# First layer of the MLP's last tile ahead of the end of the tile in front, last squares on either engine, one scaling behind an addition

## The edit

Three edits. In the last quarter, in all tiles but the first, the square of the first layer may be done on ScalarE or on VectorE, as the scheduler chooses. The scaling of the last subtile but one also reads the second half of the last subtile, so it comes after the last addition to it. And the second layer's last piece of the tile in front of the last is taken out of the interleaving and recorded after it.

```diff
--- before.py
+++ after.py
@@ -1341,7 +1341,13 @@
                         A(r_[:, 0:w], p_[:, 0:w], AF.Relu, pk, rk)
                         if mb == 1:
                             flush()
-                        Vtt(a_.t[:, mb, 0:w], r_[:, 0:w], r_[:, 0:w], ALU.mult, rk, a_.k((mb * 512, w)))
+                        o = a_.t[:, mb, 0:w]
+                        if qd == 3 and t > 0:
+                            P.op(("act", "dve"), (lambda e: e.activation(out=o, in_=r_[:, 0:w], func=AF.Square),
+                                                  lambda e: e.tensor_tensor(out=o, in0=r_[:, 0:w], in1=r_[:, 0:w], op=ALU.mult)),
+                                 rk, a_.k((mb * 512, w)), cost=(0.19 + 0.00083 * w, 0.13 + 0.00109 * w))
+                        else:
+                            Vtt(o, r_[:, 0:w], r_[:, 0:w], ALU.mult, rk, a_.k((mb * 512, w)))
                         if t == NT - 1 and mb == 7:
                             done_w(2)
                     return (1.73 * w / 512, f)
@@ -1362,8 +1368,9 @@
                 sumsq(s, j_[:, :].bitcast(BF16), jk)
 
                 def whole():
+                    more = x1k(NS - 1, 1) if s == NS - 2 else []
                     Vstt(x1v(s), x1v(s), rstd[:, c:c + 1], fnw.t[:, :], ALU.mult, ALU.mult,
-                         x1k(s) + [("rstd", c)] + fnw.k(), x1k(s))
+                         x1k(s) + [("rstd", c)] + fnw.k() + more, x1k(s))
                     store(s)
                 late.append(whole)
 
@@ -1449,7 +1456,9 @@
                 run(w1_stage(*todo1.pop(0)))
                 while len(todo2) > len(todo1) + 1:
                     run(w2_stage(*todo2.pop(0)))
-            weave(w1_stage(*todo1.pop(0)), w2_stage(*todo2.pop(0)))
+            before = w2_stage(*todo2.pop(0))
+            weave(w1_stage(*todo1.pop(0)), before[:-1])
+            run(before[-1:])
             run(w2_stage(*todo2.pop(0)))
             assert not todo2
             flush()
```

## What the kernel has to compute

```python
def rmsnorm(x, w):
    xf = x.astype(jnp.float32)
    y = xf * lax.rsqrt(jnp.mean(xf * xf, axis=-1, keepdims=True) + EPS)
    return (y * w.astype(jnp.float32)).astype(x.dtype)

def reference(x, c, ...):
    ...
        # p = h @ w_in; GLA branch y_a, convolution branch y_b
        z = jax.nn.sigmoid(ga) * y_a + jax.nn.sigmoid(gb) * y_b
        x = x + gate1[:, None, :] * (z @ w_out[l])
        # D_MODEL = 1024, D_FF = 4096
        h2 = modulate(rmsnorm(x, norm2_w[l]), shift2, scale2)
        m = jnp.square(jax.nn.relu(h2 @ w_mlp1[l])) @ w_mlp2[l]
        x = x + gate2[:, None, :] * m
    return rmsnorm(x, final_norm_w)
```

## Baseline

| quantity | before |
|---|---|
| time, median of 3 runs (lowest to highest) | 1281.63 us (1280.64 to 1282.39) |
| the profiled execution's own time | 1279.36 us |
| its span on the slowest core (core 6) | 1277.7 us |
| spans of the even cores, of the odd cores | 1275.8 to 1277.7 us, 1247.5 to 1250.3 us |
| mean granted TensorE clock, core 6 | 0.982 |
| busy, core 6: TensorE, VectorE, ScalarE | 95%, 58%, 32% of the span |
| chain that ended last, share of TensorE | 92% |

### Profiler output for the unedited kernel

One profiled execution on the slowest core, in us unless ns is written; L12 is line 12 of the kernel. 1 busy time (PEld: TensorE's weight loads), 2 busy tenths in 40 slices (PEclk: granted clock), 3 DMA queues, 4 the chain that ended last, 5 costly groups with the idle time before them and its releaser, 6 DMA issues.

```text
span 1277.7 us, 19969 instructions; the slowest of 8 cores (1247.5 to 1277.7 us)
## 1 busy us (share of the span) xinstructions
PE 1219.8 (95%) x7036; PEld 651.3 (51%) x7036; DVE 739.7 (58%) x1230; ACT 403.1 (32%) x943; POOL 97.0 (8%) x150
## 2 busy tenths in 40 slices
PE   1599999999999999999999999999999999999996
PEld 1365665555555555555555545555445545544552
DVE  2547876776666543333333476766656656656885
ACT  2457776421111332111111255421121121122442
POOL 3003433400000000000000000000000000000000
PEclk8699999999999999999999999999999999999998
DMA  8930100533535411111122900032220330033222
GB/s 192 271 104 2 51 2 33 117 59 68 107 59 99 92 34 34 34 33 34 33 40 50 322 3 1 5 79 41 35 58 1 66 66 2 1 66 67 100 99 85
DMA packets 16025, 84.41 MB, mean 66 GB/s; under 512 B 2112, under 2 KB 2208, under 8 KB 10288
## 3 DMA queue, kind: packets, MB, share of 16 engines
q0 software_dynamic: 8784, 58.76, 23.1%
q1 hardware_dynamic: 6992, 24.03, 5.0%
q10 hardware_dynamic: 144, 0.26, 0.1%
HBM read 124.40 MB, written 8.91 MB: 104 GB/s over the span
## 4 chain that ended last, share of the span: by engine, by line
PE 92%; DMA 3%; DVE 2%; issue 1%; POOL 1%; ACT 1%; POOLq 0%; DVEq 0%; ACTq 0%
PE psf L478 90%; DMA wsl_a<-w_ada 2%; PE psf L488 2%; DMA wsl_a<-w_conv 1%; DVE S_a L445 0%; DVE Bt_a L471 0%; DVE tmp_a L430 0%; DVE scb_a L430 0%; POOL xb_a L556 0%; DVE x_a L430 0%; POOL wsl_a L522 0%; DVE hT_a L433 0%; ACT on_a L423 0%; POOL S_bf_a L439 0%; DVE wsl_a L460 0%
## 5 line engine op out<-in xcount | busy, mean ns | idle before, releaser
L478 PE MATMUL psf<-hT_a,wsl_a 128*128 128x384 bf16 (+1 forms) x3520 | 671.5, 347 | 1.1 <-DVE scb_a L430 0.5
L478 PEld LDWEIGHTS psf<-hT_a,wsl_a 128*128 128x128 bf16 x3520 | 343.3, 98 | 299.7 <-issue 5.3
L423 ACT ACTIVATE tmp_a<-psf 128x512 f32<-128x512 f32 (+1 forms) x280 | 149.0, 533 | 547.7 <-PE psf L478 536.1
L478 PE MATMUL psf<-wsl_a,aT_a 128*128 128x512 bf16 (+1 forms) x1096 | 240.0, 380 | 2.3 <-DVE aT_a L430 2.3
L478 PEld LDWEIGHTS psf<-wsl_a,aT_a 128*128 128x128 bf16 x1096 | 107.3, 98 | 130.1 <-issue 5.0
L430 DVE TENSOR_TENSOR aT_a<-tmp_a 128x384 bf16<-128x384 f32 (+1 forms) x160 | 97.0, 611 | 110.8 <-ACT tmp_a L423 106.4
L430 DVE TENSOR_TENSOR tmp_a<-tmp_a,psf 128x384 f32<-128x384 f32 (+1 forms) x80 | 48.6, 607 | 158.0 <-ACT tmp_a L423 158.0
L430 DVE TENSOR_TENSOR x_a<-x_a,tmp_a 128x512 f32<-128x512 f32 x171 | 117.8, 689 | 18.4 <-DVE tmp_a L430 3.7
L430 DVE TENSOR_TENSOR tmp_a<-psf,g2b_a 128x512 f32<-128x512 f32 (+1 forms) x137 | 94.0, 686 | 36.7 <-PE psf L478 36.2
L439 POOL TENSOR_SCALAR S_bf_a<-S_a,dec 128x256 bf16<-128x256 f32 x64 | 59.1, 941 | 140.7 <-DVE S_a L445 140.7
L478 PE MATMUL psf<-cbuT_a,wsl_a 128*128 128x384 bf16 (+1 forms) x320 | 65.4, 347 | 0.0
(11 more groups left out here) (139 smaller groups left out, 840.3 us busy)
## 6 DMA issues: line engine op xcount, KB each, us to landing
wsl_a<-w POOLq DMA_DIRECT2D x16, 1024.0 KB, 9.5
wsl_a<-w_ada POOLq DMA_DIRECT2D x12, 1024.0 KB, 11.1
x_a<-x_cur SPq DMA_DIRECT2D x17, 512.0 KB, 6.2
wsl_a<-w_merge POOLq DMA_DIRECT2D x8, 1024.0 KB, 8.2
out<-x_a SPq DMA_DIRECT2D x16, 512.0 KB, 2.6
wsl_a<-w_conv POOLq DMA_DIRECT2D x8, 768.0 KB, 7.1
xb_a<-x_cur SPq DMA_DIRECT2D x9, 512.0 KB, 4.5
xb_a<-x_cur POOLq DMA_DIRECT2D x8, 512.0 KB, 19.8
```

The source lines that it names most:

```text
L423: P.op("act", lambda e: e.activation(out=out, in_=in_, func=func, **kw), r, w, cost=0.19 + 0.00083 * size(in_) + (0.2 if "accum_out" in kw ...
L478: ins = e.matmul(out=o, lhsT=l, rhs=rh, start=st, stop=sp_)
```

## Timing with the edit

New time over old: 0.9965, so close to no change.

| | before | after |
|---|---|---|
| time, median (lowest to highest) | 1281.88 us (1280.54 to 1468.81, 6 runs) | 1276.21 us (1275.72 to 1278.41, 6 runs) |
| the profiled execution's own time | 1279.36 us | 1275.97 us |
| its span on the slowest core (core 6) | 1277.7 us | 1274.3 us |
| spans of the even cores | 1275.8 to 1277.7 us | 1271.7 to 1274.3 us |

The ratio is 0.9965, with a 95% interval of 0.9953 to 0.9977: about 4.5 us faster, 2.9 to 6.0 by the interval (the medians differ by 5.7). The 1468.81 us is a slow execution, left out of the ratio; in one of like length with the new order alone, 1469.28 us, the four cores of one die were granted 0.835 to 0.862.

The account below looks back on a forecast made before the run. TensorE was taken to bound the even cores until 1252.7 us. The last addition about 4.1 us earlier, less 0.5 us for the stores, gave -3.6 us: 1278.0 us, between 1275.8 and 1280.8; chances 0.74 faster, 0.21 same, 0.05 slower.

Parts of the forecast that it names:

- The idle TensorE: Before the last tile's second layer: a 3.62 us second-layer piece covers TensorE's 2.29 us wait for the last square.
- The clock behind the idle time: In the 4.80 us behind TensorE's pause: 0.64 granted instead of 1.00 costs some 1.7 us, 2.3 if all at 1.2 GHz.
- VectorE falls behind: In the last four second-layer subtiles: VectorE needs some 4.0 us each against TensorE's 3.62, lagging about half a us at each.
- the last scaling's new place: At VectorE's end: moving the scaling behind the last addition takes about 1.2 us off that chain, roughly paying for the lag.
- The squares: Last quarter's first-layer squares on ScalarE: help VectorE a little and move nothing else; no size given.
- The final stores: At the end: the store of the last subtile but one shares DMA engines with the two final stores; 0.5 us taken off.
- The other side: Last quarter: squares before ReLUs on ScalarE make TensorE wait, 2 us a gap, ending near 1284 us; chance of slower 0.05.

## Afterwards

### Why the prediction was right, and what each part was worth

The forecast was 1278.0 us, a gain of 3.6 us, and the kernel took 1276.21 us, 4.5 us less than before by the ratio of 0.9965 (0.9953 to 0.9977). The main cause is the new order of the end: recording the second-layer piece of the tile in front behind the last tile's first layer. With that edit alone the kernel took 1276.51 us. Counted from the first matmul of the last tile's first layer, its end came 3.5 us earlier, of the 3.9 us that the whole change gives.

- **The idle TensorE.** The prediction read 2.29 us of idle TensorE, in which it waited for the last square, and held that a second-layer piece of 3.62 us put in there would cover it. It did: the matmuls of the second layer now follow the first layer without a pause.
- **The clock behind the idle time.** The prediction took 1.7 us for the 4.80 us behind the pause, over which the mean granted clock was 0.64 (and up to 2.3 us, if all of it ran at 1.2 GHz, which was not so). It cost 1.69 us: with 14 matmuls whose result nothing reads (filler) put into the pause, the last second layer took 10.54 us instead of 12.23, though it started at the same moment, and the kernel's end came 1.7 us earlier with the rest of the order unchanged.
- **The parts of the gain.** Of the 3.9 us some 1.7 are the clock's. The end came at 44.2 us from that first matmul with filler and at 42.4 with the new order alone: these 1.8 us are the useful work in the pause and the scaling that the scheduler then puts behind the last addition, less VectorE's lag and the later landing of the final stores. No run parts them further. The last 0.4 are the squares', below. TensorE ended 4.13 us earlier, where 4 to 4.6 were forecast; 2.29 and 1.69 make 3.98 of it, and 0.15 isn't assigned.
- **VectorE falls behind.** The prediction held that VectorE would lag at the end and that the last scaling's new place, worth 1.2 us, would about pay for the lag. The last addition came 4.3 us earlier against a forecast of 4.1, but that it came so close is in part luck. With the new order alone it came only 3.7 us earlier: it ended 4.12 us behind TensorE, against 2.73 with the scaling moved on the old order, a lag of 1.39 us where the scaling's place had saved 1.0. The squares, which the prediction counted as nothing, gave 0.55 us back. And the edit that moves the scaling adds nothing: with the new order alone the scheduler put the scaling behind the last addition anyway. On the old order the edit made the last addition 1.0 us earlier and the end only 0.5.
- **The squares.** "Help VectorE a little and move nothing else" was the step that failed, by a small amount. Freed alone, on the old order, they made the end 0.3 us later; on the new order the last addition came 0.55 us earlier with them and the end 0.4 (42.0 against 42.4 us). They act through VectorE's list. Where they are freed it is shorter and ends ahead of the place where, in the four kernels without them, an addition waited 0.46 us for its product instead of 0.10; and scalings come to stand at other places between products and additions, which cost or saved some 0.2 us each.
- **The final stores.** The prediction took 0.5 us off because the store of the last subtile but one comes close to them. The step from their issue to the end of the span grew from 4.28 to 4.37 us to 4.75 to 4.83, by 0.4. About half of that goes with the edit that moves the scaling: without it, on the new order, the step was 4.56 to 4.64 us.
- **The other side.** The prediction's way to a slower kernel, TensorE waiting for a bank or for ScalarE in the last quarter because squares stand in front of ReLUs there, was not seen: from the last tile's first layer on TensorE shows no pause at all, and with the squares freed alone the ratio was 1.0001 (0.9991 to 1.0010).

The forecast time was 1.8 us too high. Some 0.3 us of that is the sum (3.9 in the trace against 3.6). The rest, 1.5 us, is no more than the time moves that the forecast was counted from: the kernel before took 1281.63 us as the median of its first three executions and 1279.62 as the median of 35 others. No trace assigns that difference.

### What to carry to other kernels

Price a pause of TensorE with the clock that falls behind it: here 2.29 us of idle time cost 3.98 us of TensorE on eleven of twelve cores. To close it, put independent work that has to be done anyway (one piece of the tile in front) between the producer of the last operand and its use; matmuls whose result nothing reads get the clock back but not the pause, 1.7 us instead of 3.5. Before adding a dependence to force an order, look at the order the scheduler comes to with the main edit alone: here it came to the same order, and the dependence cost a wait. And leave some distance between the last large store and the final ones, which took 0.4 us longer from issue to end where it was issued 0.93 us ahead of them instead of 2.65.

### What the runs showed of the hardware

- The same idle time doesn't always bring the clock down. Over the kernel before, the kernel with only the scaling moved and the kernel with only the squares freed, twelve even cores had an idle TensorE of 2.26 or 2.29 us at the same place; on eleven the matmuls behind it took 12.23 us or 12.22, on one 10.54, with 1.00 granted. A single core's trace would have shown either. The Trainium skill (TensorE: Matmul & The Clock Gate, "Part 1: The HAM clock gate (the "warmup" mystery)") says that the gate follows how busy TensorE has lately been. It also says, of a kernel's start, that the number of slow matmuls differs between runs of one kernel; the traces here show such a difference near a kernel's end, with 0.64 and 1.00 behind the same pause.
- An addition that reads the product directly in front of it on VectorE started 0.10 us after the product's end in most pairs; an operation that reads nothing of the one in front started 0.08 us before that one's recorded end (1257.35 behind 1256.74 and 0.69). So on a VectorE that sets the end, another operation between the two of a pair is worth some 0.2 us.
- One pair in each of four kernels showed 0.46 us instead of 0.10, on all sixteen even cores, always behind the 2618th instruction of VectorE in the trace, though the pair there belongs to another subtile in one of the four. The two kernels whose VectorE does 2615 and 2613 instructions show no such pause. A pause can thus hang on an operation's place in the engine's list; why it stands there isn't known.
